# The third expert weight piece behind the last normalized rows, the last residual store behind the gathers, and a row scaling in two halves

## The edit

On the queue of loads, the third weight piece (c = 2) waits until the last store of normalized rows has landed (`m_out1`) instead of until those rows have been computed (`m_set`). The store of the last residual rows is issued after the fourth piece (c = 3), which waits for the first two gathers, and no longer after the third. On TensorE the rank sums of batch 1 stand one k-slice (three products) earlier within the last row tile. On VectorE the product of row tile 7's `x1` with its scale row is made in two halves: the first ahead of the slots of batch 1, the second behind the second half of `x1` and ahead of `add_up`.

```diff
@@ sync
                 if c == 2:
-                    sp.wait_ge(S["m_set"], NT)
+                    sp.wait_ge(S["m_out1"], 16 * (NT // 2))
                 if c == 3:
                     sp.wait_ge(gath[0], 16)
                     sp.wait_ge(gath[1], 16)
                 if c == RAW - 1:
                     sp.wait_ge(S["rexp_in"], 1)
                 sp.dma_start(raw[c][:], exp_w[first[c][0]][first[c][1]]).then_inc(raw_in[c], 16)
-                if c == 2:
+                if c == 3:
                     sp.dma_start(x1_d[P * (NT - 1):P * NT, :], x1[(NT - 1) % 2][:]).then_inc(x1_out[(NT - 1) % 2], 16)
@@ tensor
-            out_product(t, 1, range(3, 7))
+            out_product(t, 1, range(3, 6))
             ranks(1, main[:, 0, 0:512])
-            out_product(t, 1, range(7, KT)).then_inc(S["main_done"], 1)
+            out_product(t, 1, range(6, KT)).then_inc(S["main_done"], 1)
@@ vector
             best_group(1)
             best_experts(1)
+            par = t % 2
+            dve.wait_ge(S["m_out1"], 16 * (t // 2))
+            tt(m_row[par][:, 0:512], x1[par][:, 0:512], rows[:, 2, 0:512], ALU.mult)
             slots(1, main[:, 0, 0:512])
             x1_part(t, 512, D, "main_done", N_MAIN + t + 1, "x1_set")
+            tt(m_row[par][:, 512:D], x1[par][:, 512:D], rows[:, 2, 512:D], ALU.mult)
             add_up(1)
-            par = t % 2
-            dve.wait_ge(S["m_out1"], 16 * (t // 2))
-            tt(m_row[par][:], x1[par][:], rows[:, 2, :], ALU.mult)
             row_std(t)
```

## The computation

```python
# block(...), last layer; then rmsnorm(x, final_norm_g)
x = x + g1 * (jnp.concatenate([y_rnn_l, y_conv_l], axis=-1) @ w_out)
m_l = (rmsnorm(x, norm2_g) * (1 + sc2) + sh2).reshape(-1, d)
x = x + g2 * hier_moe(m_l, *moe_args).reshape(x.shape)

# hier_moe(xt, ...)
g_logits = xf @ wg + bg                      # 4 groups, top 1
e_logits = (xf @ we + be).reshape(t_n, N_GROUPS, EXPERTS_PER_GROUP)
e_in_grp = e_logits[jnp.arange(t_n), grp]
top_p, top_local = lax.top_k(jax.nn.softmax(e_in_grp, axis=-1), TOP_K)
gates = p_g * top_p / jnp.sum(top_p, axis=-1, keepdims=True)
# every expert on its tokens:
(jax.nn.silu(xblk @ w_gate[e]) * (xblk @ w_up[e])) @ w_down[e]
```

## Where the time went without the edit

| what | before |
|---|---|
| median of 3 runs (lowest to highest) | 1096.78 us (1096.37 to 1098.25) |
| the profiled execution: its time, its span | 1095.2 us, 1093.4 us |
| mean granted TensorE clock | 0.987 |
| PE busy (TensorE matmuls) | 1036.7 us, 95% of the span |
| DVE busy (VectorE) | 894.7 us, 82% |
| ACT busy (ScalarE) | 640.2 us, 59% |

### One profiled run, no edit

The page is one execution under the profiler, slowest core; times in us unless marked ns, Lnnn a source line. Parts: engine busy times, 40 slices in busy tenths (PEclk is TensorE's granted clock), DMA queues, the critical chain, the costliest instruction groups (busy, mean ns, idle before and its releaser), DMA issues.

```text
span 1093.4 us, 13886 instructions
## 1 busy us (share of the span) xinstructions
PE 1036.7 (95%) x4890; PEld 836.4 (76%) x4890; DVE 894.7 (82%) x903; ACT 640.2 (59%) x582; POOL 186.8 (17%) x186
## 2 busy tenths in 40 slices
PE   4999998999998999899999999999999999999965
PEld 2777676688886888888888888888888888888842
DVE  2666889986887446769999999999999999999937
ACT  5759888711112112446777777777777776767714
POOL 0110010000000000022732313131313232222300
PEclk9999999999999999889999999999999999999989
DMA  9820202325746332579999999999999999999449
GB/s 326 291 64 1 77 1 78 115 77 193 231 155 250 116 116 97 212 305 422 424 396 378 381 380 376 389 379 385 373 390 376 385 385 377 386 392 378 182 177 390
DMA packets 73868, 295.38 MB, mean 270 GB/s; under 512 B 12678, under 2 KB 47590, under 8 KB 61543
## 3 DMA queue, kind: packets, MB, share of 16 engines
q1 hardware_dynamic: 64024, 277.54, 67.3%
q0 software_dynamic: 9504, 16.80, 4.1%
q10 hardware_dynamic: 304, 0.57, 0.1%
HBM read 283.33 MB, written 29.36 MB: 286 GB/s over the span
## 4 chain that ended last, share of the span: by engine, by line
PE 59%; DVE 7%; DMA 5%; issue 2%; ACT 2%; SPq 0%; POOLq 0%; DVEq 0%; ACTq 0%
PE lat L743 10%; PE lat L745 10%; PE lat L744 10%; PE main L743 8%; PE main L744 8%; PE main L745 8%; PE main L1032 3%; DVE w_lo L1788 2%; DMA fin_y<-y_d 1%; PE b L1063 1%; DVE rows L1722 1%; PE b L915 1%; DMA piece<-in_w_in 1%; DMA m_d<-m_row 1%; DVE odd_sum L1722 1%
## 5 line engine op out<-in xcount | busy, mean ns | idle before, releaser
L1788 DVE TENSOR_TENSOR w_lo<-raw,w_hi 128x2048 fp32r<-128x2048 f32 x192 | 428.7, 2286 | 19.8 <-ACT w_hi L1331 19.8
L1331 ACT ACTIVATE w_hi<-raw 128x2048 fp32r<-128x2048 f32 x192 | 353.3, 1910 | 4.8 <-PE lat L745 4.5
L743 PE MATMUL lat<-w_hi,xT_hi 128*128 128x512 f32 x496 | 199.7, 403 | 0.4 <-DVE xT_lo L2033 0.2
L745 PE MATMUL lat<-w_hi,xT_lo 128*128 128x512 f32 x496 | 193.7, 391 | 0.0
L744 PE MATMUL lat<-w_lo,xT_hi 128*128 128x512 f32 x496 | 193.5, 390 | 0.0
L743 PE MATMUL main<-h_hi,ws_hi 128*128 128x512 f32 x320 | 128.3, 401 | 1.6 <-DVE ws_lo L1738 0.9
L676 POOL DMA_INDIRECT y_d<-y_e,id_now x32 | 67.6, 2112 | 347.4 <-DVE y_e L2048 345.3
L745 PE MATMUL main<-h_hi,ws_lo 128*128 128x512 f32 x320 | 124.8, 390 | 0.0
L744 PE MATMUL main<-h_lo,ws_hi 128*128 128x512 f32 x320 | 124.6, 389 | 0.0
L743 PEld LDWEIGHTS lat<-w_hi,xT_hi 128*128 128x128 f32 x496 | 93.5, 188 | 26.9 <-DVE w_lo L1788 8.0
L745 PEld LDWEIGHTS lat<-w_hi,xT_lo 128*128 128x128 f32 x496 | 93.1, 188 | 20.3
(11 more groups left out here) (318 smaller groups left out, 1628.6 us busy)
## 6 DMA issues: line engine op xcount, KB each, us to landing
raw<-in_exp_w_gate SPq DMA_DIRECT2D x32, 2048.0 KB, 14.2
raw<-in_exp_w_up SPq DMA_DIRECT2D x32, 2048.0 KB, 16.3
raw<-in_exp_w_down SPq DMA_DIRECT2D x32, 2048.0 KB, 15.5
piece<-in_ada_w SPq DMA_DIRECT2D x16, 1024.0 KB, 5.3
piece<-in_w_in SPq DMA_DIRECT2D x10, 1024.0 KB, 6.1
ada_buf<-in_ada_w SPq DMA_DIRECT2D x8, 1024.0 KB, 13.0
fin_y<-y_d SPq DMA_DIRECT2D x8, 1024.0 KB, 12.0
x_all<-in_x SPq DMA_DIRECT2D x2, 2048.0 KB, 11.3
```

The lines of the kernel that those rows point to most:

```text
L743: pe.matmul(out_ap, a[0], b[0], start=first, stop=False)
L745: return pe.matmul(out_ap, a[1], b[0], start=False, stop=last)
L1331: act.activation(w_hi[k][:], raw[c.slot][:, UNIT * hf:UNIT * hf + UNIT], ACT.Copy).then_inc(S["hi_done"], 1)
L1788: dve.tensor_tensor(w_lo[k][:], raw[c.slot][:, UNIT * hf:UNIT * hf + UNIT], w_hi[k][:], ALU.subtract)\
```

## Forecast, written ahead of the run

The prediction took TensorE's in-order gate table and keep-warm products to bound the first expert's start, so most of the earlier gather was off the path. Gather 0.5 plus VectorE 0.8 made 1.3 us, so 1095.4 us, range 1093.2 to 1097.4.

## On the chip

The kernel needs nearly the same time, 0.3% less.

| what | before | after |
|---|---|---|
| median, 9 runs each on the same chips (lowest to highest) | 1094.27 us (1093.62 to 1098.25) | 1092.26 us (1090.91 to 1093.43) |
| ratio of the times, 95% interval | 1 | 0.997 (0.9957 to 0.9982) |
| the profiled execution: its time, its span | 1095.2 us, 1093.4 us | 1093.43 us, 1091.4 us |

The change made the kernel 0.3% faster by the ratio of the times, some 3 us; the two medians lie 2.0 us apart. Before 440 us and after 475 us the two traces hold the same work. First the chain of waits of the kernel after, 443 to 530 us (start us, us, what). Where the earlier trace rows had the store and the gather, VectorE's table of gates and TensorE's own products stand now.

What follows compares the result with a forecast made beforehand.

Steps and rivals of the forecast that it cites:

- The rows' store and the gather: Between output projection and first expert: rows land at about 456 us, gather waits for token numbers, lands near 466, over 4 us earlier.
- VectorE's share: Ahead of the rank sums: half the 1.21 us product fills a 1.26 us gap, rank sums one k-slice earlier; together 0.8 us.
- of the earlier gather 0.5 us counts: Ahead of the first expert: TensorE is busy in order from 461.88 to 469.92 us, waiting only 0.54 us for the gather.
- The strongest way to the other side: Residual store behind the fourth piece takes over 10.25 us, VectorE waits before its third weight piece; time about 1099 us.

## Review

### Why the prediction was wrong

The direction was right, the size too small. 1.3 us were forecast, 1095.4 us from 1096.78 (which makes 1095.48); measured were 1092.26 us and a ratio of 0.997, about 3 us, and a repeat gave 0.9958 (0.9943 to 0.9974), 4 to 5 us. The starting time had a large part in the distance: 1096.78 us is the median of three runs, and with six more it is 1094.27, so 2.5 of the 3.1 us between the forecast and the measured time come from there.

The main cause of the measured gain is that the gather no longer sets the start of the first expert. With the normalized rows' store landing in 4.7 instead of 10.25 us, the gathered rows are there before TensorE asks for them, and the first expert's first product came at 471.30 us, 2.87 us earlier than in the trace before, and at 471.40 in the repeat. In all three traces of the kernel before TensorE stood for the gather (0.54, 2.75 and 1.77 us).

- **The rows' store and the gather were foreseen.** The forecast had the rows land near 456 us and the gather bound by its token numbers. The changed kernel's third weight piece, which waits for the landing, was issued at 457.1, and the gather was released by the token numbers at 458.6.
- **VectorE's share was foreseen roughly.** 0.8 us were forecast for the product in two halves and the earlier rank sums. The last rank sums started 0.63 us earlier (456.42 to 455.79). Alone, with the loads left as they were, these edits gained nothing (1097.86 against 1095.96 us, ratio 0.9992 to 1.003): TensorE finished earlier and stood 2.27 us for a gather that came no earlier.
- **The step that failed: "of the earlier gather 0.5 us counts".** It took the wait of 0.54 us in one trace for all that the gather held back, and the gate table's and keep-warm products (the latter filler whose results nobody reads) between 461.88 and 469.92 us, 8.04 us, for a block of fixed length, only to be moved. In the changed kernel that block lasted 6.94 us (460.43 to 467.37), and the filler ahead of it 1.36 instead of 2.22, because the clock fell over 4 us later. The later fall is not the change's own: in two further traces of the kernel before the clock fell as late, in the microsecond from 462, and the block ended at 467.46 and 468.05, but there TensorE stood for the gather until 470.21 and 469.83. What the change does is let an early end count. The first product's 2.87 us add up from rows: 0.63 VectorE; 0.82 from the last rank sums to the gate table (5.46 to 4.64); 1.85 from the gate table to the turn of the gathered rows (8.58 to 6.73, the wait of 0.54 in it); less 0.43 because the turn now ran partly at the lower clock (3.71 to 4.14).
- **What was not asked: whether the one trace was the usual course.** There are two, and it was the cheaper. In the two further traces, with waits of 2.75 and 1.77 us, the upper clock was back only at 480.0 and 479.4 us, the first products took 0.63 us and not 0.40, and the executions took 1099.47 and 1099.88 us. Of 56 runs of the kernel before beside the experiments 15 lay above 1097 us, and with the engines' edits alone 7 of 12; of 21 runs of the changed kernel none, and of 12 with only the queue of loads changed none either. The worst time before was 1100.44 us, after 1093.43.
- **That a wait at the lower clock in that place costs was shown by putting one back.** The changed kernel without the ten keep-warm products stood 3.24 us for the gather. Its turn of the gathered rows started 1.4 us earlier, counted from the issue of the second weight piece, but its upper clock came back at 475.0 instead of 468.5 us, and its ratio to the kernel before was 0.9994 (0.9982 to 1.0006), where the changed kernel's was 0.997 and 0.9958. The two were not run side by side, so the ratios are compared and not the times.
- **The strongest way to the other side came in one of two traces, and cost nothing there.** The residual store, feared to land after 10.25 us or more and to hold up VectorE's third weight piece, landed in 9.1 us in the first trace, where VectorE waited 0.81 us for ScalarE, as before (0.83). In the repeat it landed in 10.2, and VectorE waited 2.26 us for it; but TensorE's next wait for VectorE was 0.67 us in both.

The Trainium skill, "TensorE: Matmul & The Clock Gate", section "What's actually happening", has the throttled state as the default, which activity releases, and only two levels; on the levels the windows agree, with 0.50 and 1.00 and mixed numbers only in a window with a change in it. The same section has the monitor run free of the kernel's start. Three traces of the same kernel before agree with that: the clock fell in the microsecond from 457 in one and from 462 in two.

Two things stay open. The whole change and the loads alone differ by 3 us in their medians (1092.04 and 1095.08 us), while their traces show 0.7 to 1.3 us up to the first product. A fall of the clock in the last expert, in one of two traces of the loads alone and in none of two of the whole, does not fill the rest: it made that expert 1.6 us longer, but the store behind it took 1.5 us less. And six more filler products in the kernel before took away the wait in its trace but left the median as it was (ratio 0.9987 to 1.0012), so how much of the gain comes from the end of the dearer course is not settled. It is not all of it: the fastest runs on the same chip are 1093.46 us before and 1089.71 after, nearly as far apart as the medians.

### What to carry to other kernels

Where an engine with a gated clock has little to do ahead of a long dense stage, look at the granted clock up to the first dense products: what ends the wait there also decides at which clock the stage begins. An edit that only lets such an engine finish earlier can gain nothing if the next input comes no earlier, so pull in the input first. A short wait in one trace is not all that a late input costs: in another execution the same engine may be done sooner and stand longer. And when runs of one kernel spread by more than the gain that is sought, take more runs for the starting time and a second trace before working out a sum from the first.

### What the runs showed of the hardware that was not expected

Nearly the same products in the same order met the clock's fall at different points: in the eleven traces it came between 457 and 464 us, in ten of them after 459. While TensorE was at the lower level, it could be busy without a stop for long before the upper one returned: from 461.88 to about 469.9 us in the kernel before, from 470.18 to 479.5 with the engines alone changed. In the second trace of the kernel before, the upper level was already back in the microsecond from 466 and the clock fell again in the 2.75 us of the wait.

A second such place lies in the last expert, where TensorE stands some 2.6 us for the hidden values: in six of the eleven traces the clock fell in or just behind that wait, and the products there took 7.3 instead of 5.7 us. Of those 1.6 us the next store gave most back, with 4.5 to 5.3 us instead of 6.1 to 6.5.
